# Loading the first inputs of a prompt attention during the job before it, into buffers that the job has finished with

**Profile.** The page is one execution under the profiler, slowest core; times in us unless marked ns, Lnnn a source line. Parts: engine busy times, 40 slices in busy tenths (PEclk is TensorE's granted clock), DMA queues, the critical chain, the costliest instruction groups (busy, mean ns, idle before and its releaser), DMA issues. The chain is left out here.

```text
span 1502.1 us, 37536 instructions
## 1 busy us (share of the span) xinstructions
PE 1421.7 (95%) x16154; PEld 1290.2 (86%) x16154; DVE 800.5 (53%) x1595; ACT 583.8 (39%) x1189; POOL 233.3 (16%) x331
## 2 busy tenths in 40 slices
PE   6999999999999799999999989999999997998997
PEld 6989898887899799999999858889999996665785
DVE  6737236777831367777777463652111212775535
ACT  6626246787721122222222322441111132786424
POOL 0000000000000256555556320000001000111000
PEclk9999999999999899999999899999999998999999
DMA  5724122557682345344553255033333344431202
GB/s 203 220 58 102 59 87 91 169 166 215 207 225 88 72 109 113 87 101 113 116 115 88 59 184 188 23 134 115 86 86 105 87 129 131 144 103 33 86 29 91
DMA packets 244279, 173.47 MB, mean 115 GB/s; under 512 B 148720, under 2 KB 218288, under 8 KB 243200
## 3 DMA queue, kind: packets, MB, share of 16 engines
q1 hardware_dynamic: 210967, 155.56, 36.2%
q10 hardware_dynamic: 33152, 15.60, 3.5%
HBM read 110.97 MB, written 60.46 MB: 114 GB/s over the span
## 5 line engine op out<-in xcount | busy, mean ns | idle before, releaser
L357 PE MATMUL mix_acc<-mix_high,mix_w_high 128*128 128x364 f32 (+1 forms) x768 | 178.4, 341 | 15.8 <-DVE mix_w_low L584 13.5
L357 PE MATMUL mix_acc<-mix_low,mix_w_high 128*128 128x364 f32 (+1 forms) x768 | 172.7, 333 | 1.4 <-DVE mix_low L570 1.4
L357 PE MATMUL mix_acc<-mix_high,mix_w_low 128*128 128x364 f32 (+1 forms) x768 | 171.8, 332 | 0.0
L357 PEld LDWEIGHTS mix_acc<-mix_high,mix_w_high 128*128 128x128 f32 x768 | 130.5, 190 | 34.7 <-issue 17.7
L357 PEld LDWEIGHTS mix_acc<-mix_low,mix_w_high 128*128 128x128 f32 x768 | 133.6, 190 | 2.0 <-DVE mix_low L570 1.8
L357 PEld LDWEIGHTS mix_acc<-mix_high,mix_w_low 128*128 128x128 f32 x768 | 133.5, 190 | 0.0
L1451 PE MATMUL out_acc<-qkvg_room_r_high,qkvg_room_w_high 128*128 128x364 f32 (+1 forms) x320 | 105.7, 330 | 3.0 <-issue 1.9
L584 DVE TENSOR_TENSOR mix_w_low<-mix_wt,mix_w_high 128x1024 fp32r<-128x1024 f32 x32 | 39.2, 1225 | 126.4 <-ACT mix_w_high L429 126.1
L1451 PE MATMUL out_acc<-qkvg_room_r_low,qkvg_room_w_high 128*128 128x364 f32 (+1 forms) x320 | 105.1, 329 | 0.0
L1451 PE MATMUL out_acc<-qkvg_room_r_high,qkvg_room_w_low 128*128 128x364 f32 (+1 forms) x320 | 105.1, 329 | 0.0
L443 ACT ACTIVATE mix_out<-mix_acc 128x364 f32<-128x364 f32 (+1 forms) x96 | 38.3, 472 | 158.7 <-PE mix_acc L357 158.6
(11 more groups left out here) (263 smaller groups left out, 3424.1 us busy)
## 6 DMA issues: line engine op xcount, KB each, us to landing
mix_wt<-in_w_in SPq DMA_DIRECT2D x32, 512.0 KB, 4.4
qkvg_room_wt<-in_w_att SPq DMA_DIRECT2D x20, 512.0 KB, 4.0
delta_bk<-scr_bk SPq DMA_DIRECT2D x17, 512.0 KB, 4.7
delta_kr<-scr_kr SPq DMA_DIRECT2D x17, 512.0 KB, 7.1
scr_kr<-mix_outs SPq DMA_DIRECT2D x16, 512.0 KB, 3.9
scr_bk<-mix_outs SPq DMA_DIRECT2D x16, 512.0 KB, 4.6
early_xpad<-in_xpad SPq DMA_DIRECT2D x8, 548.5 KB, 8.8
scr_xg<-early_xs SPq DMA_DIRECT2D x8, 544.0 KB, 3.0
```

Source lines behind the costliest of these rows:

```text
L357: mm = pe.matmul(acc[:, s, k, 0:width], w[:, s, d, :], r[:, d, n0:n0 + width], start=d == 0 and q == 0, stop=d == DT - 1 and q == 2)
```

**Timings so far.**

| | us |
|---|---|
| runs | 1501.59, 1504.48, 1505.64 |
| median | 1504.48 |
| the profiled execution | 1503.96 |
| its span on the core | 1502.1 |
| PE busy in the span | 1421.7 (95%) |
| DVE busy | 800.5 (53%) |
| ACT busy | 583.8 (39%) |
| POOL busy | 233.3 (16%) |

**Computes.**

```
q, k, v, gate = split(x @ w_in)                      # 1024 + 256 + 256 + 1024 columns
for each block of 128 queries (8 prompt blocks):
    keys, values = block before + own block          # 256 keys; block 0 has only its own 128
    s = q @ k.T * scale - slope[head] * distance     # dead where outside of the window
    p = softmax(concat[s, sink[head]])[..., :-1]
    o = p @ v
out = (o * silu(gate)) @ w_out
x = layer_norm(alpha * x + out)
```

**Patch.** A function `first_of_attention` now makes the tiles `q_in`, `gate`, `v_in` and `keys` of the attention, and their loads, ahead of the projections. It lays `q_in` over `wt`, `gate` over `out`, `v_in` over `w_high` and `keys` over `w_low`; `attention` takes them over. To match, `keys` has its place ahead of the head, so that places 0 and 1 lie on slot 0 of `w_low`, as the first half of the values lies on slot 0 of `w_high`. SP, in the block of the projections:

- after the weights of the last job are split (`w_split` at 20): the queries of tiles 0 and 1;
- then the stores of the sample caches and the wait for them, as before;
- after the matmuls of job 18 (`acc_made` at 57): the keys of tiles 0 and 1, eight pieces, and the values of tiles 0 to 3.

In the attention's block SP begins with the other half of the values, waits until the gate's stores have landed (ACT's wait at the end of its list is gone), and goes on with the gates.

```diff
@@ def attention_projections(..., sample, behind)   # sync(sp), behind the last load of weights
+        sp.wait_ge(w_split, JOBS)
+        behind["load_queries"](sp)
         sample["store"](sp)
+        sp.wait_ge(acc_made, 3 * (JOBS - 1))
+        for t in range(2):
+            behind["load_keys"](sp, t, t, behind["keys_loaded"][t])
+        behind["load_values"](sp, 0)
...
@@ scalar(act, banks, spare)
-        for s in range(2):
-            act.wait_ge(stored[s], 32 * JOBS // 2)
...
+def first_of_attention(nc, group, scr):
     with Tensors(nc, "att", group) as m:
+        d = {"q_in": m.sb("q_in", 128, 2, DT, 128), "gate": m.sb("gate", 128, 2, DT, 128)}
+        m.sb("gap", 128, 128)
+        d["v_in"], d["keys"] = m.sb("v_in", 128, TILES, 2, 128), m.sb("keys", 128, 4, KVH, 128)
...
+    def load_keys(sp, block, place, done):
+        for e in range(2):
+            for h in range(2):
+                dst = d["keys"][64 * h:64 * h + 64, place, :, :].rearrange("p (i e) k -> p i e k", e=2)
+                sp.dma_start(dst[:, :, e, :], scr["ak"][block, 64 * e:64 * e + 64, :, :]).then_inc(done, 16)
+
+    def load_values(sp, k):
+        tiles = slice(TILES // 2 * k, TILES // 2 * k + TILES // 2)
+        sp.dma_start(d["v_in"][:, tiles], scr["av"][tiles].rearrange("t p j n -> p t j n")).then_inc(d["v_loaded"][k], 16)
+
+    def load_queries(sp):
+        for t in range(2):
+            sp.dma_start(d["q_in"][:, t], scr["aq"][t]).then_inc(d["loaded"][t], 16)
...
@@ attention: sync
+                first["load_values"](sp, 1)
                 for t in range(TILES):
                     slot = t % 2
                     if t >= 2:
                         sp.wait_ge(scored, 4 * (t - 1))
-                    sp.dma_start(q_in[:, slot], scr["aq"][t]).then_inc(loaded[slot], 16)
-                    if t and PLACE[t] <= PLACE[t - 1]:
-                        load_keys(t - 1, PLACE[t] - 1, keys_loaded[t % 2])
-                    load_keys(t, PLACE[t], keys_loaded[t % 2])
+                        sp.dma_start(q_in[:, slot], scr["aq"][t]).then_inc(loaded[slot], 16)
...
                     if t == 0:
-                        sp.dma_start(v_in[:], scr["av"][0:TILES].rearrange("t p j n -> p t j n")).then_inc(v_loaded, 16)
+                        for done in ag_stored:
+                            sp.wait_ge(done, 32 * (DT + 4 + DT) // 2)
...
@@ attention: tensor
-                                           keys[p, g, 128 * (PLACE[t] + 1) - width(t):128 * (PLACE[t] + 1)], start=True, stop=True)
+                                           keys[p, PLACE[t] + 1 - len(blocks(t)):PLACE[t] + 1, g, :], start=True, stop=True)
...
-                        pe.wait_ge(v_loaded, 16)
                         for k in range(TILES // 2):
+                            pe.wait_ge(v_loaded[k // 2], 16)
                             turn_values(k)
```

More of the change, by code:

```diff
@@ L1726, in _, with attention_projections @@
                     follow["vector"](dve, turn[0:2])
-def attention_projections(nc, group, a, scr, tables, parts, wt, weights, out, sample):
+def attention_projections(nc, group, a, scr, tables, parts, wt, weights, out, sample, behind):
     m = Tensors(nc, "qkvg", group)
@@ L1830, in scalar @@
             sample["scalar"](act, n - GATE, spare)
-        for s in range(2):
-            act.wait_ge(stored[s], 32 * JOBS // 2)
-    return {"load_first": load_first, "sync": sync, "split_first": split_first, "vector": vector, "tensor": tensor, "scalar": scalar,
+    return {"stored": stored, "load_first": load_first, "sync": sync, "split_first": split_first, "vector": vector, "tensor": tensor, "scalar": scalar,
             "pool": sample["pool"]}
@@ L1989, in sample_attention, with attention @@
     return {"load_caches": load_caches, "load_new": load_new, "store": store, "pool": pool, "tensor": tensor, "scalar": scalar, "vector": vector}
-def attention(nc, group, a, scr, outp, o, tables, o_sample, ahead):
+def first_of_attention(nc, group, scr):
     with Tensors(nc, "att", group) as m:
-        q_in, keys = m.sb("q_in", 128, 2, DT, 128), m.sb("keys", 128, KVH, 4 * 128)
-        v_in, gate = m.sb("v_in", 128, TILES, 2, 128), m.sb("gate", 128, 2, DT, 128)
+        d = {"q_in": m.sb("q_in", 128, 2, DT, 128), "gate": m.sb("gate", 128, 2, DT, 128)}
+        m.sb("gap", 128, 128)
+        d["v_in"], d["keys"] = m.sb("v_in", 128, TILES, 2, 128), m.sb("keys", 128, 4, KVH, 128)
+        d["room"] = 4 * DT * 128 + 128 + 4 * KVH * 128 + 2 * TILES * 128
+        for name in ("loaded", "keys_loaded", "v_loaded"):
+            d[name] = [m.sem(f"{name}{i}") for i in range(2)]
+    def load_keys(sp, block, place, done):
[9 more added lines that the diff above has]
+            sp.dma_start(d["q_in"][:, t], scr["aq"][t]).then_inc(d["loaded"][t], 16)
+    d["load_keys"], d["load_values"], d["load_queries"] = load_keys, load_values, load_queries
+    return d
+def attention(nc, group, a, scr, outp, o, tables, o_sample, first, ag_stored, ahead):
+    with Tensors(nc, "att", group) as m:
+        m.sb("first", 128, first["room"])
+        q_in, gate, v_in, keys = (first[x] for x in ("q_in", "gate", "v_in", "keys"))
         v_rows = m.sb("v_rows", 128, TILES, 256)
@@ L2013, in attention @@
         pv = m.ps("pv", 128, 2, 512)
-        loaded = [m.sem(f"loaded{i}") for i in range(2)]
-        keys_loaded = [m.sem(f"keys_loaded{i}") for i in range(2)]
+        loaded, keys_loaded, v_loaded = first["loaded"], first["keys_loaded"], first["v_loaded"]
         gate_loaded = [m.sem(f"gate_loaded{i}") for i in range(2)]
-        v_loaded, v_turned, v_kept = m.sem("v_loaded"), m.sem("v_turned"), m.sem("v_kept")
+        v_turned, v_kept = m.sem("v_turned"), m.sem("v_kept")
         scored, biased, lowered, sunk, sink_turned = (m.sem(x) for x in ("scored", "biased", "lowered", "sunk", "sink_turned"))
@@ L2072, in _ @@
                         sp.wait_ge(scored, 4 * (t - 1))
-                    sp.dma_start(q_in[:, slot], scr["aq"][t]).then_inc(loaded[slot], 16)
-                    if t and PLACE[t] <= PLACE[t - 1]:
-                        load_keys(t - 1, PLACE[t] - 1, keys_loaded[t % 2])
-                    load_keys(t, PLACE[t], keys_loaded[t % 2])
+                        sp.dma_start(q_in[:, slot], scr["aq"][t]).then_inc(loaded[slot], 16)
+                        if PLACE[t] <= PLACE[t - 1]:
+                            first["load_keys"](sp, t - 1, PLACE[t] - 1, keys_loaded[t % 2])
+                        first["load_keys"](sp, t, PLACE[t], keys_loaded[t % 2])
                     if t == 0:
-                        sp.dma_start(v_in[:], scr["av"][0:TILES].rearrange("t p j n -> p t j n")).then_inc(v_loaded, 16)
+                        for done in ag_stored:
+                            sp.wait_ge(done, 32 * (DT + 4 + DT) // 2)
                     if t >= 2:
@@ L2426, in program @@
             halves_of_weights(t, 0)
+        behind = first_of_attention(nc, m, scr)
         with Tensors(nc, "qkvg_room", m) as t:
@@ L2430, in program @@
             parts = tuple(t.sb(f"r_{x}", 128, DT, N, dtype=F32R) for x in ("high", "low"))
-            follow = attention_projections(nc, m, a, scr, tables, parts, wt, weights, out, sample)
+            follow = attention_projections(nc, m, a, scr, tables, parts, wt, weights, out, sample, behind)
             project_and_norm(nc, m, a, "out1", a["w_out"], 0, x, parts, (first_weights, second), w_raw, w_out_loaded, DT, lines,
                              scr["y"], a["x_rows"], None, None, follow, begun)
-        attention(nc, m, a, scr, outp, o, tables, o_sample,
+        attention(nc, m, a, scr, outp, o, tables, o_sample, behind, follow["stored"],
                   lambda sp: sp.dma_start(w_raw[:], a["w_att_out"][0]).then_inc(w_raw_loaded, 16))
```

**Forecast.** PE, busy for 95% of the span, was taken as the bound, so gains had to come from its idle time or slow clock. Terms 4.8 + 0 + 0.6 + 4.1 = 9.5 us, off 1504.48, gave 1495.0 us, range 1491.5 to 1499.3.

**Outcome.** The edit saved 0.56% of the run time.

The change makes the kernel faster: 1498.86 us in the median (1495.20 to 1506.07, 20 runs) against 1506.9 us for the kernel before (1501.59 to 1514.4, 20 runs). The ratio is 0.9944, with a 95% interval of 0.9931 to 0.9957, so 8.4 us less (6.5 to 10.4). Predicted were 9.5 us, a ratio of 0.9937. The time forecast was 1495.0 us in a range of 1491.5 to 1499.3: the measured median lies inside, by only 0.4. Of the 3.9 us by which it misses 1495.0, 2.4 belong to the kernel before, whose median over 20 runs is 1506.9 and not the 1504.48 of three, and 1.1 to the smaller gain; the rest is the difference between a ratio and a difference of medians.

The account below looks back on a forecast made before the run.

Parts of the forecast that it names:

- The start: Change of blocks: with tile 0's queries and keys already loaded, PE needs only the barrier; gain 4.8 us.
- The clock at the start: PE's first tile: after 2.5 us of idle the clock falls to 0.50 again; gain 0, at most 1.0 us.
- Tile 1's keys: Tile 1's scores: PE's 1.11 us stop for keys goes, passing through only in part; gain 0.6 us.
- Tile 2's queries: Tile 2's scores: fewer bytes ahead end PE's 2.5 us stop and 1.6 us of slow clock; gain 4.1 us.
- The values' half: Attention's start: the half of the values still loaded late arrives in time; cost 0, at most 0.5 us.
- The loads in the last gate job: End of the projections: preloads behind the sample stores land 4.1 us before PE's start; cost 0.
- tile 2's queries still stop PE: Rival at tile 2: the stop stays, only 5.4 us gained, 1499.1 us; chance 0.15.
- Slow to enter the block: Rival at the change of blocks: PE's own entry eats up to 4.8 us, 1499.8 at full price; chance 0.11.
- ACT the bound: Rival in the first two tiles: ACT paces them, half of 4.1 us is gained, 1497.0 us; chance 0.06.
- Preloads too late: Rival at the attention's start: keys land late behind thirteen sample stores, kernel slower, 1511.3 us; chance 0.03.
- no effect: Rival at the attention's start: PE waits at 1261.5 for something else the trace hides, 1504 us; chance 0.03.

Follow-up runs that it names:

- e4: The changed kernel with twelve unread matmuls on PE behind its last projections work, to keep it busy until the barrier: stage 119.1 us, ratio 0.9942 to the kernel before.
- e2: The changed kernel with only tile 0's queries and keys preloaded, tile 1's loaded in the attention's block: stage 122.2 us, ratio 0.9956 to the kernel before.
- e6: e5 with seven unread matmuls on PE behind its last projections work: stage 119.1 us, ratio 0.9950 to the kernel before.
- e3: The changed kernel with neither half of the values preloaded, both issued first in the attention's block: stage 120.5 us, ratio 0.9949 to the kernel before.
- e8: e6 with the 2 MB of output weights issued behind tile 2's loads: stage 118.4 us, ratio 0.9929 to the kernel before.
- e7: e2 with the 2 MB of output weights issued behind tile 2's loads: stage 120.3 us, ratio 0.9951 to the kernel before.
- e1: The kernel before, nothing preloaded, with the 2 MB of output weights issued behind tile 2's queries and keys: stage 127.6 us, ratio 0.9971 to the kernel before.
- e5: The changed kernel with ACT doing four of DVE's eight last copies in the projections' block: stage 118.3 us, ratio 0.9949 to the kernel before.

**Why the prediction was right.**

Measured on the stage, 8.71 us against 9.5:

- *The start*, 4.8: right, 4.78. The barrier, not the loads, now sets it, and ACT's dropped wait played no part: its last stores, issued at 1259.37 and 1259.78, landed within 3.2 us, well ahead of DVE's copies. PE's first score stood 0.19 us behind the start of ACT's table load, within the 0.5 foretold.
- *The clock at the start*, 0: right. 2.50 us of idle were again followed by 0.50, up to about 1276.6. e4 measures what staying at 1.00 is worth, 1.2 us of stage, a little more than the bound of 1.0.
- *Tile 1's keys*, 0.6: the mis-sized term. The 1.11 us of idle went, yet from the last sample matmul to the last work ahead of tile 2's scores it took 1283.72 - 1259.00 = 24.72 us before and 1285.30 - 1265.31 = 19.99 now: 4.73 less, no more than the start alone. At least two things took the 0.6 back: the low clock lasted until 8.8 us after PE's first score, where before it had been 6.2, so that the turns of the values took 3.93 us for 3.18 and tile 1's first scores 1.26 for 1.13; and a wait of 0.29 us for POOL's `att_wide` appeared (0.75 + 0.13 + 0.29 = 1.17, against the 1.11 that went). ACT, which was to come earlier, idled 0.93 us for the slow turns instead, where it had not waited for them before. In e4, at 1.00 throughout, PE asks for tile 2 16.16 us after its first score (1281.34 + 0.60 - 1265.78), here 17.49. The working asked whether ACT could come earlier, not whether PE would be as fast at the new place. What is left, -0.05, is the low end of its range, 0.
- *Tile 2's queries*, 4.1: the size is right, 8.71 - 4.73 = 3.98. The rate behind it was not: they landed at 1272.50 + 10.5 = 1283.0, 15.4 us behind the block's first issue, where the working had 12.7 at 363 GB/s and 16.4 at 278. 4.46 million bytes in 15.4 us are 290 GB/s, and 297 counted from the end of that issue, at 1268.0. The working took 363 because the slower rate held small pieces of keys, which are gone; without them the average is still low. Two windows show that most of it is lost in the first 2 us, with 116 GB/s, and why so little moves there is not shown:

```profile
1268.00:1270.00 2.00, 1.88 (x16) 1.58 (x16) 0.79 (x7) 0.90 (x1) 0.26 (x1) 0.50 0.37 116
1270.00:1283.00 13.00, 12.49 (x80) 9.32 (x80) 8.20 (x54) 11.70 (x50) 2.50 (x11) 0.75 0.99 348
```

  The queries and their keys (by about 1283.8) were still ahead of PE, which asked at 1285.30, but by 1.5 us, not 3.6. Some 0.7 of that came from PE being late itself: it asked 17.5 us after its first score (1284.70 + 0.60 - 1267.81), where the working had 16.8 (1278.3 - 1261.5); that help was luck, the other side of the term before. e2 and e6 show how thin it was: 0.75 MB more ahead, or PE a little earlier, and the stop is back.
- *The values' half*, 0: right (0.2 in e3, with both halves late). *The loads in the last gate job*, 0: right, by the 38.7 us that both kernels take from the last load of weights. The keys went out some 6 us later than worked out, but PE's start was later as well, and the room was larger.

The rivals: *tile 2's queries still stop PE* did not happen, though by a margin smaller than its chance of 0.15 may suggest. *Slow to enter the block* is refuted: in the changed kernel and in e2 to e8, where the loads had landed, PE's first matmul came 0.2 us behind the start of ACT's table load. In the changed kernel that is 0.47 us behind DVE's last copy. The fetch of a new page that the Trainium skill describes ("Runtime: NRT & Kernel Launch", section "Instruction fetch mechanics") shows in no run here as a cost of microseconds; whether a branch here needed one is not on record. *ACT the bound* did not hold here, but comes next: ACT is busy for 12.99 of the 13 us from 1277 to 1290, and PE waits 1.40 us for it in e4 and 1.54 in e6. *Preloads too late* and *no effect* did not occur.

**What to carry to other kernels.**

A load that is late at the start of a stage hides the next late one in the same queue. Count the bytes ahead of the transfer that is needed next, and divide by the rate from the first issue to the last landing of a whole sequence like it, not by that of its best window. A preload pays twice, where it is used and by the bytes that it takes out of the queue, and the second may be all of it (tile 1 here); moving a bulk load back by one step can buy the same (e7), but not while the tile before is late as well (e1). A removed wait passes through only as far as the next engine and the clock behind it let it: look there before adding the terms.

**What the hardware showed that I had not expected.**

- The length of an idle stretch alone did not tell whether the clock would fall: 2.50 us were followed by 0.50 in the changed kernel, e2, e3 and e7, and 1.86 us in e1 too; 1.49 us in e5 by 0.50, but only 2 us after the restart; 2.05 us kept 1.00 in the earlier trace rows and again in e2, and 1.54 us inside tile 0 kept it in e6 and e8. What PE did before and behind the gap differed in each; what decides was not settled.
- The loads showed 363 to 403 GB/s in short windows, but 278 to 297 from the first issue to the last landing of a sequence. In e2 the difference decided whether PE stopped.
